# Depthwise convolution of an encoder block moved from GpSimd to VectorE, one instruction per tap and channel tile

## What was changed

The convolution leaves POOL. DVE does it, with one instruction for each tap and each channel tile: 31 x 8 = 248, each on 128 x 66 elements. Tap 0 of a tile multiplies by the weight and adds the bias; each later one multiplies by its weight and adds the sum so far. DVE does two taps of the four tiles of a half (8 instructions) beside each chunk, directly behind the chunk's `split`: the first half beside i = 17 to 32, the second beside i = 33 to 48. Each instruction counts `conv_tapped` up and waits until the tap before it of the same tile (four instructions back) is counted. POOL goes from the rotation of k straight to the root of q and `rotate_q`. PE (at i = 48) and POOL (the LayerNorm) wait for `conv_tapped` to reach 248 in place of `conv_ready`.

```diff
-Q_ROOT_TAP = 12
+CONV_AT = (17, 33)
+TAPS_A_CHUNK = 2
...
-                pool.wait_ge(c_stored, 4 * b + 4)
-                step(pool.tensor_tensor(out, c_near[:, tiles, 0:MIX], tap_weight(0), ALU.mult))
-                for k in range(1, CONV_K):
-                    step(pool.tensor_tensor(tap, c_near[:, tiles, k:k + MIX], tap_weight(k), ALU.mult))
-                    step(pool.tensor_tensor(out, out, tap, ALU.add))
-                    if b == 0 and k == Q_ROOT_TAP:
-                        pool.wait_ge(q_ms_ready, 1)
-                        root(q_rstd[0:MIX, :], q_ms[0:MIX, :]).then_inc(q_rstd_ready, 1)
-                        rotate_q()
-                pool.tensor_tensor(out, out, col("conv_b", half * b, half).unsqueeze(2).to_broadcast([P, half, MIX]),
-                                   ALU.add).then_inc(conv_ready, 1)
...
-            conv_half(0)
-            conv_half(1)
+            pool.wait_ge(q_ms_ready, 1)
+            root(q_rstd[0:MIX, :], q_ms[0:MIX, :]).then_inc(q_rstd_ready, 1)
+            rotate_q()
...
-            pool.wait_ge(conv_ready, 2)
+            pool.wait_ge(conv_tapped, KC * CONV_K)
...
+            def conv_taps(b, k):
+
+                before = half * (CONV_K * b + k)
+                if k == 0:
+                    dve.wait_ge(c_stored, 4 * b + 4)
+                for tile in range(half * b, half * b + half):
+                    near, out = c_near[:, tile, k:k + MIX], conv[:, tile, :]
+                    weight = col("conv_w", CONV_K * tile + k)
+                    if k == 0:
+                        ins = dve.tensor_scalar(out, near, weight, col("conv_b", tile), ALU.mult, ALU.add)
+                    else:
+                        dve.wait_ge(conv_tapped, before - half + tile % half + 1)
+                        ins = dve.scalar_tensor_tensor(out=out, in0=near, scalar=weight, in1=out, op0=ALU.mult,
+                                                       op1=ALU.add)
+                    ins.then_inc(conv_tapped, 1)
+
             for i in range(MIX_C - GLU_C):
                 split(GLU_C + i)
+                for b in range(2):
+                    for k in range(CONV_K):
+                        if i == CONV_AT[b] + k // TAPS_A_CHUNK:
+                            conv_taps(b, k)
...
-                    pe.wait_ge(conv_ready, 2)
+                    pe.wait_ge(conv_tapped, KC * CONV_K)
```

More of the change, by code:

```diff
@@ L399, in build @@
         c_stored = sem("c_stored")
-        conv_ready = sem("conv_ready")
+        conv_tapped = sem("conv_tapped")
         mean_summed = sem("mean_summed")
@@ L1126, in gate_evacuate @@
                                          op0=ALU.mult, op1=ALU.add).then_inc(gate_evacuated, 1)
+            half = KC // 2
+            def conv_taps(b, k):
[12 more added lines that the diff above has]
+                    ins.then_inc(conv_tapped, 1)
             for i in range(MIX_C - GLU_C):
                 split(GLU_C + i)
+                for b in range(2):
+                    for k in range(CONV_K):
+                        if i == CONV_AT[b] + k // TAPS_A_CHUNK:
+                            conv_taps(b, k)
                 if 2 <= i < 2 + TT:
```

## The program it belongs to

```python
h = rmsnorm(x, norm_mix_g);  z = h @ w_in + b_in
q, k, v, cv, gates = split(z)             # 1024 | 512 | 512 | 2048 | 4096 columns
a = block_attention(rope(rmsnorm(q)), rope(rmsnorm(k)), v) @ w_attn_o
u, ug = split(cv, 2)
c = u * sigmoid(ug)
c = depthwise_conv(c, conv_dw_w, conv_dw_b)      # 31 taps, centred
c = silu(layernorm(c, conv_ln_g, conv_ln_b)) @ w_conv_o
x = x + (sigmoid(g_a) * a + sigmoid(g_c) * c) @ w_out
# then a gated feed-forward of width 5632 and a last rmsnorm
```

## The kernel as it stood

| what | value |
|---|---|
| median of 3 runs | 869.77 us |
| lowest and highest | 869.27 and 881.15 us |
| span of the profiled execution, slowest core (4) | 867.1 us |
| PE / DVE / ACT / POOL busy in it | 706.7 / 614.9 / 523.1 / 401.9 us |
| loaded per core | 253.69 MB, 293 GB/s over the span |

### Profiler output for the unedited kernel

The page is one execution under the profiler, slowest core; times in us unless marked ns, Lnnn a source line. Parts: engine busy times, 40 slices in busy tenths (PEclk is TensorE's granted clock), DMA queues, the critical chain, the costliest instruction groups (busy, mean ns, idle before and its releaser), DMA issues.

```text
span 867.1 us, 7928 instructions; the slowest of 8 cores (849.2 to 867.1 us)
## 1 busy us (share of the span) xinstructions
PE 706.7 (82%) x3022; PEld 469.2 (54%) x3022; DVE 614.9 (71%) x403; ACT 523.1 (60%) x449; POOL 401.9 (46%) x262
## 2 busy tenths in 40 slices
PE   6779997991799901989999989797987979879875
PEld 4568874661456601645556556555645656556553
DVE  2434665894489900679989987787967889788776
ACT  3354354762476800576678876776767767767575
POOL 0002893499999987314506442505315045052342
PEclk9899997996899955899999999989999999999997
DMA  8969997995498910599999999999999999999992
GB/s 237 307 218 314 346 318 283 320 344 217 155 322 298 293 49 0 180 327 342 367 302 347 347 347 328 346 342 350 328 348 344 342 333 348 343 344 331 347 332 66
DMA packets 38444, 254.73 MB, mean 294 GB/s; under 512 B 4545, under 2 KB 4867, under 8 KB 8451
## 3 DMA queue, kind: packets, MB, share of 16 engines
q1 hardware_dynamic: 37232, 250.10, 85.1%
q10 hardware_dynamic: 1175, 4.13, 1.7%
HBM read 253.69 MB, written 0.52 MB: 293 GB/s over the span
## 4 chain that ended last, share of the span: by engine, by line
POOL 41%; PE 27%; issue 8%; DVE 8%; ACT 8%; DMA 6%; SPq 2%; ACTq 0%; POOLq 0%; DVEq 0%
POOL conv L639 9%; POOL conv_tap L638 9%; PE bank L1306 8%; PE bank L1307 7%; PE bank L1308 7%; DVE w_low L1031 7%; ACT w_high L742 6%; DMA kv_x<-xt_all_dram 4%; POOL f_sum L701 3%; POOL f_tap L702 3%; POOL f_tap L700 3%; POOL f_sum L699 3%; PE bank L1320 2%; DMA loc_x<-xt_loc_dram 2%; PE bank L1321 2%
## 5 line engine op out<-in xcount | busy, mean ns | idle before, releaser
L1031 DVE TENSOR_TENSOR w_low<-w_raw,w_high 128x2048 fp32r<-128x2048 f32 x223 | 528.8, 2392 | 141.1 <-ACT w_high L742 139.8
L742 ACT ACTIVATE w_high<-w_raw 128x2048 fp32r<-128x2048 f32 x223 | 424.2, 1912 | 182.4 <-PE bank L1308 147.9
L699 POOL TENSOR_TENSOR f_sum<-f_near,par 128x256 f32<-128x256 f32 x11 | 26.6, 2416 | 228.1 <-ACT f_near L950 228.1
L1306 PE MATMUL bank<-w_high,h_high 128*66 128x512 f32 x176 | 74.6, 424 | 33.6 <-DVE w_low L1031 33.5
L1306 PE MATMUL bank<-w_high,loc_high 128*66 128x512 f32 (+1 forms) x224 | 93.0, 415 | 1.1 <-DVE w_low L1031 1.0
L1307 PE MATMUL bank<-w_low,loc_high 128*66 128x512 f32 (+1 forms) x224 | 90.2, 403 | 0.0
L1308 PE MATMUL bank<-w_high,loc_low 128*66 128x512 f32 (+1 forms) x224 | 90.1, 402 | 0.0
L1320 PE MATMUL bank<-w_high,u_pair 128*128 128x512 f32 x176 | 75.4, 428 | 12.0 <-DVE w_low L1031 11.2
L639 POOL TENSOR_TENSOR conv<-conv,conv_tap 128x264 f32<-128x264 f32 x60 | 79.0, 1317 | 4.7
L1320 PE MATMUL bank<-w_high,h_pair 128*128 128x512 f32 x176 | 72.0, 409 | 11.0 <-DVE w_low L1031 10.7
L638 POOL TENSOR_TENSOR conv_tap<-c_near,par 128x264 f32<-128x264 f32 x60 | 74.3, 1239 | 4.6
(11 more groups left out here) (184 smaller groups left out, 1001.5 us busy)
## 6 DMA issues: line engine op xcount, KB each, us to landing
w_raw<-w_up_dram SPq DMA_DIRECT2D x88, 1024.0 KB, 32.5
w_raw<-w_in_dram SPq DMA_DIRECT2D x63, 1024.0 KB, 10.3
w_raw<-w_down_dram SPq DMA_DIRECT2D x40, 1024.0 KB, 32.3
w_raw<-w_out_dram SPq DMA_DIRECT2D x16, 1024.0 KB, 14.2
w_raw<-w_attn_o_dram SPq DMA_DIRECT2D x8, 1024.0 KB, 6.2
w_raw<-w_conv_o_dram SPq DMA_DIRECT2D x8, 1024.0 KB, 12.2
x_tok<-x_all_dram SPq DMA_DIRECT2D x4, 1024.0 KB, 17.0
w_raw<-w_down_dram SPq DMA_DIRECT2D x16, 256.0 KB, 15.7
```

The costliest lines, as they stand in the source:

```text
L699: pool.tensor_tensor(f_sum[:, :, :], f_near[:, :, 1:1 + OWN], tap(1), ALU.mult)
L742: act.activation(high, w_raw[s][:, :], ACT.Copy).then_inc(high_split, 1)
L1031: dve.tensor_tensor(low[:, :], raw[:, :], high, ALU.subtract).then_inc(low_split, 1)
L1306: pe.matmul(ps, high[:, k0 + kk, :], wh, start=start, stop=False)
```

## On the chip

New time over old: 0.973, so faster.

The changed kernel takes 846.17 us (median of 4 runs, 843.87 to 849.89) against 869.52; the ratio of its runs to those of the kernel before is 0.973, 95% interval 0.9681 to 0.9778. On a second chip it was 844.84 us and 0.9684 (0.9656 to 0.9712). The forecast was 843, range 829 to 860.

A forecast was written before the change was run, and what follows sets the result against it. Weight loads bound it from 370 us, before that PE's waits for POOL. With VectorE the new bound there, 867.1 - 31 = 836, plus 4 kept back and 2.7 between span and median, gave 843 us, range 829 to 860.

The forecast's parts named there:

- The bound and the place of the gain: i = 17 to 48: VectorE bounds throughout; all behind it moves forward one for one, 31 us in all.
- Price of a tap: Convolution on VectorE: one tap instruction every 0.196 us, first taps 0.13; 48 us in all, bounds 35 and 75.
- rival B: Cheap taps on VectorE, 0.14 us each: 13 us less, time 830; chance 0.10.
- The sum: VectorE's work from i = 17 to 48: 140.7 us, plus 4 for POOL's delays, ending at 314.
- POOL's chain: Root and rotation of q, started at i = 20: 24 us beside busy VectorE, ready at 211.
- rival A: POOL locked out by VectorE until its wait at i = 27, q at 227.7: time 850 to 854; chance 0.25.
- the limit of 216: Time in us by which q must be turned round, or chunk 26 is late for ACT's copy of 29.
- The hand-over of the mean: After i = 48, two splits, a gate evacuation and an o_low, 5.3 us: mean copied at 319.5, 28.5 us sooner.
- 3 us sooner: Split of i = 52, now 6.2 us after that of 51: 3 us gained without PE's half-clock return from its stall.
- the 4 us that I kept back: 4 us of the 31 us gain withheld for waits appearing in a schedule without slack, making the span 840.
- rival D: PE's short pauses halve its clock, 5.2 us a chunk, making PE the bound: time about 883; chance 0.05.
- Rival C: Dear taps on VectorE: at 0.30 us each 27 us more, 870; at 0.25, 856; chance 0.12.

The follow-up runs named there:

- the bunched kernel: The changed kernel with four taps (16 instructions) a chunk in place of two, halves done at i = 24 and 40: 853.76 us, ratio 0.9786.

## Looking back

### Why the prediction was right, and where it was not

- **The bound and the place of the gain:** right. The gain lies between i = 17 and 52 on every core, and the rest follows: 512.6 us behind it before on the slowest core, 514 to 517 after. That nothing is given back later is not quite what the first chip shows: the mean over the cores is 2.8 us longer than before (515.1 against 512.4). On the second chip the kernel with only q earlier, which changes nothing there, has a mean of 516.7 and the changed kernel 516.4, so no loss shows there, and the 2.8 may be the scatter of executions; I leave it open.
- **Price of a tap:** 0.196 forecast, 0.198 measured. The nearest row held, from PSUM or not. The estimate of 0.129 us from the Trainium skill ("VectorE: DVE Perf Modes", the section on the TRN2 errata) is not borne out for this operation, and rival B with it. The first taps cost more than I took: 0.98 us for four, 0.23 each and not 0.13; this is under 1 us in all (8 x 0.10).
- **The sum:** 144.7 us from the split of 17 to the end of i = 48 forecast (310 - 169.35 + 4), 145.8 measured (171.94 to 317.73). It is this close in part because errors cancel. POOL cost 1.7 us more than forecast and the first taps 0.8, but `normalise`, taken at 0.691 us from a stretch where POOL worked beside it, takes 0.48 here, where POOL does nothing beside it (0.00 us from 260 to 300), which is 8 x 0.21 = 1.7 us less.
- **POOL's chain:** rival A did not come. The chain took 17.3 us (190.06 to 207.34), not 24. Counted from the split of 17, which starts 2.6 us later than before, it was ready at 204.7 on core 5 and at 208 on most cores, 8 to 11 us ahead of the limit of 216. My 1.8 us of delay per operation was spread evenly; in fact three operations waited and four came through in a row. On core 5 it held VectorE up by 5.7 us (6.89 - 1.66 and 2.74 - 2.28), where I had 4, and the run without it shows that these are paid in full.
- **The hand-over of the mean:** here a step failed. The mean was to be copied 150 us behind the split of 17; on core 5 it is 154.2, and 152.5 to 153.2 on the six cores with the higher clock. VectorE waits 0.41 and 1.13 us for ScalarE in i = 49 and 50 and 1.48 for PE. And the "3 us sooner" behind it, from PE's return at half clock, was 1.2: the split of 52 starts 5.0 us after that of 51, against 6.2 before. I had read the 6.2 as a matter of the clock alone. But in this place VectorE is no longer the bound; PE works without a pause, with the channel mean in between, and ScalarE and VectorE wait for it (core 5, then core 6, the split of 52 included in both):

```profile
316.00:332.00 16.00, 16.00 (x85) 11.52 (x84) 10.22 (x15) 10.50 (x12) 4.27 (x2) 0.81 0.69 226
307.00:320.00 13.00, 13.00 (x78) 9.30 (x77) 9.20 (x14) 9.53 (x12) 4.26 (x2) 1.00 0.70 246
```

  Even at 1.00 on core 6 the split of 52 starts 4.6 us after that of 51. The two misses are 4.0 and 1.8 us; the 4 us that I kept back without a named place covered most of them, but was not derived from them.
- **The clock, rival D:** six cores of the profiled execution show a mean granted clock of 0.89 to 0.93, between the levels of 1.2 and 2.4 GHz in long stretches (0.75 to 0.83 on core 5), cores 6 and 7 0.95. From the split of 17 to the end of that of 48 core 5 takes 142.0 us at 0.76 to 0.83 and core 6 142.6 at 0.93 to 0.96. PE has so much slack in this stretch that the clock doesn't count. Behind it, where PE is the bound, it does: from there to the split of 52 cores 4 and 5 take 15.1 us and the others 12.4 to 13.1.
- **Rival C** is the one that the runs price: at about 0.29 us a tap the time is that of before (870.29, ratio 0.9964).

What I had not asked is how deep VectorE's bound goes. Down to 16 taps, 22 us lower, it holds, on three cores no longer quite; below them the wait for q and PE's attention, at 3.5 us a chunk, take over.

### What to carry to other kernels

When an elementwise chain moves to the engine that is already nearly full, add up what that engine does per chunk of the pipeline, with the price of the new instruction from the same operation at the same size, and compare it with the pace of each other engine in the same chunk: with few buffers the slowest engine of each chunk counts, not the sum over the stretch. A wait can be hidden by the very slowness that is to be removed (q here: 0 us with 31 taps, 8.9 with one). Removing the smaller of two waits in one chain moves it to the other (22.3 to 8.9 and 42.0 to 52.7, no gain).

### What the runs showed of the hardware

- A POOL operation that competes with VectorE takes up to 11.07 us in the bunched kernel (a rotation operation, the next five of which take 1.3 us each), and then several come through in a row; VectorE's taps between them are stretched instead (16 in 9.52 us, where they take 3.25). The section "Who interferes with whom" of "SBUF — State Buffer" in the Trainium skill calls the pair of ports that VectorE and GpSimd share an exclusive lock, over which a VectorE instruction with two SBUF inputs contends with a GpSimd instruction that reads SBUF. The trace agrees that the one blocks the other; here the blocking lasts over many VectorE instructions.
- POOL adds nothing for free beside a busy VectorE: about 1 us of hold-up of VectorE per rotation operation of 1.3 us, 5.7 us for the chain on core 5, where VectorE does the whole of it in 3.8 us itself (191.28 to 195.13).
- ScalarE makes a product of 128 x 66 with a weight per partition every 0.24 us, from (1.06 us less one of 0.34)/3; a multiply-and-add on VectorE takes 0.198, but an add of four tiles 0.35.
